# First rows in longer DMA rows, more places for the first weights, and the weight sums T1, T2, T3 made by GpSimd

## The edit

1. The own two blocks of rows come from a new input `x_own`, in which both tiles stand side by side for each slice of the contraction. Their loads are two of 512 columns (2 KB a row of SBUF) and one of 1024 columns (4 KB), where before there were four of 512 columns. Tile 2, the second half of `akav` and the first piece of `aq` come in one load of 4 KB rows each instead of two loads of 2 KB rows. The early loads of rows and weights are 11 instead of 15. The order of the akav unit changes with it.
2. Four more places (`q_t`, `k_t`, `v_own`, `biased`) take pieces of weights and rows early on, nine places for the first nine pieces instead of five.
3. The sums T1, T2 and T3 go from four VectorE operations a quarter to five on GpSimd, since GpSimd multiplies by the gain and sums in separate operations.
4. Orders change: `scale_p1(0)` goes ahead of `t4_high(3)` and `keep_p167` ahead of `left_high("P5")`, of a square and of `w_out_high(2)` on ScalarE; three `t4_low` go ahead of `t4_make(3)` on VectorE; `spread_rho(1)` ahead of P6(0) on TensorE.

```diff
-for _piece, _ks in ((("w", 1, 0), (0, 1)), (("x", 0), (0, 1, 2, 3)), (("x", 1), (0, 1, 2, 3)), (("w", 1, 0), (2, 3)),
-                    (("x", 2), (0, 1, 2, 3)), (("w", 1, 1), (4, 5)), (("x", 0), (4, 5, 6, 7)),
-                    (("x", 1), (4, 5, 6, 7)), (("w", 1, 1), (6, 7)), (("x", 2), (4, 5, 6, 7)), (("w", 0, 0), (0,)),
-                    (("w", 0, 0), (1,)), (("w", 0, 1), (2, 3)), (("w", 0, 2), (4, 5)), (("w", 0, 3), (6, 7))):
-    FIRST_STEPS += [(_piece, _ks)] if _piece[0] == "x" else [(_piece, (_k,)) for _k in _ks]
+for _piece, _ks, _per in ((("w", 1, 0), (0, 1), 1), (("o",), (0, 1), 2), (("w", 1, 0), (2, 3), 1), (("o",), (2, 3), 2),
+                          (("x", 2), (0, 1, 2, 3, 4, 5, 6, 7), 4), (("w", 1, 1), (4, 5, 6, 7), 1),
+                          (("o",), (4, 5, 6, 7), 2), (("w", 0, 0), (0, 1), 1), (("w", 0, 1), (2, 3), 1),
+                          (("w", 0, 2), (4, 5), 1), (("w", 0, 3), (6, 7), 1)):
+    FIRST_STEPS += [(_piece, _ks[_i:_i + _per]) for _i in range(0, len(_ks), _per)]
...
-AKAV_TURNS = [(0, (0, 1)), (1, (0, 1)), (0, (2, 3)), (1, (2, 3)), (2, (0, 1, 2, 3)), (0, (4, 5)), (1, (4, 5)),
-              (0, (6, 7)), (1, (6, 7)), (2, (4, 5, 6, 7))]
+AKAV_TURNS = [(0, (0, 1)), (1, (0, 1)), (0, (2, 3)), (1, (2, 3)), (2, range(KT)), (0, (4, 5)), (1, (4, 5)),
+              (0, (6, 7)), (1, (6, 7))]
...
-HOMES = STAGES + 2
-HOME = [(3, 0, 1, 2, 4)[n % HOMES] for n in range(20)] + [3, 0, 1, 4, 2, 0]
+HOMES = STAGES + 6
+HOME = [3, 7, 8, 0, 1, 5, 6, 2, 4] + [(3, 0, 1, 2, 4)[n % 5] for n in range(12)] + [1, 2, 4, 0, 1]
...
-            return stage[:, HOME[n], :] if HOME[n] < STAGES else flat(kv_sb[:, HOMES - 1 - HOME[n], :, :])
+            if HOME[n] < STAGES:
+                return stage[:, HOME[n], :]
+            return flat({3: kv_sb[:, 1, :, :], 4: kv_sb[:, 0, :, :], 5: q_t[:, :, :], 6: k_t[:, :, :],
+                         7: v_own[:, :, :], 8: biased[:, :, :]}[HOME[n]])
...
                 if j == 0:
-                    sp.wait_ge(first_lo, last_step(("w", 1, 1)))
+                    sp.wait_ge(split_lo, nth_split(("w", 2, 3)))
...
+            def t_make(j):
+                k1, v1, v2 = t_pair[j][:, 0:SEC], t_pair[j][:, SEC:DM], t_late[j]
+                pool.wait_ge(t_pair_in[j], 16)
+                nc.gpsimd.tensor_scalar(t_pair[j], t_pair[j], gain[:, j:j + 1], None, ALU.mult).then_inc(t_gained, 1)
+                pool.wait_ge(t_late_in[j], 16)
+                nc.gpsimd.tensor_scalar(v2, v2, gain[:, HALF_KT + j:HALF_KT + j + 1], None,
+                                        ALU.mult).then_inc(t_gained, 1)
+                pool.wait_ge(t_gained, 2 * j + 2)
+                nc.gpsimd.tensor_tensor(k1, k1, v1, ALU.subtract).then_inc(t1_made, 1)
+                nc.gpsimd.tensor_tensor(v1, v2, v1, ALU.subtract).then_inc(t3_made, 1)
+                pool.wait_ge(t1_made, j + 1)
+                pool.wait_ge(t3_made, j + 1)
+                nc.gpsimd.tensor_tensor(v2, v2, k1, ALU.add).then_inc(t2_made, 1)
...
             for n in range(SLOTS):
+                if n == 3:
+                    t_make(0)
+                    t_make(1)
+                elif n in (4, 5):
+                    t_make(n - 2)
                 pool.wait_ge(var_ready, n + 1)
...
                 else:
                     plain_state(1)
+                    spread_rho(1)
...
                 product(nth_product("P6", s) - 1)
-                if s == 0:
-                    spread_rho(1)
...
+            scale_p1(0)
             t4_high(3)
-            scale_p1(0)
...
+                if late:
+                    w_out_high(2)
+
+                keep_p167(s)
                 if nxt:
                     left_high("P5", s + 1)
                 if s + 2 < PAIRS:
                     x_square(chunk_b(s + 2))
-                if late:
-                    w_out_high(2)
-
-                keep_p167(s)
...
-            def t_make(j):
-                k1, v1, v2 = t_pair[j][:, 0:SEC], t_pair[j][:, SEC:DM], t_late[j]
-                g1, g2 = gain[:, j:j + 1], gain[:, HALF_KT + j:HALF_KT + j + 1]
-                dve.wait_ge(t_pair_in[j], 16)
-                nc.vector.tensor_scalar(v1, v1, g1, None, ALU.mult).then_inc(t_gained, 1)
-                dve.wait_ge(t_gained, j + 1)
-                nc.vector.scalar_tensor_tensor(out=k1, in0=k1, scalar=g1, in1=v1, op0=ALU.mult,
-                                               op1=ALU.subtract).then_inc(t1_made, 1)
-                dve.wait_ge(t_late_in[j], 16)
-                nc.vector.scalar_tensor_tensor(out=v1, in0=v2, scalar=g2, in1=v1, op0=ALU.mult,
-                                               op1=ALU.subtract).then_inc(t3_made, 1)
-                dve.wait_ge(t1_made, j + 1)
-                nc.vector.scalar_tensor_tensor(out=v2, in0=v2, scalar=g2, in1=k1, op0=ALU.mult,
-                                               op1=ALU.add).then_inc(t2_made, 1)
...
-            t_make(3)
             keep_turned(5)
             t_low(3)
...
+            for j in range(3):
+                t4_low(j)
             t4_make(3)
-            for j in range(HALF_KT):
-                t4_low(j)
             scale_a(1, 0)
+            t4_low(3)
```

## The computation

```python
h = rms_norm(x, g_pre)                       # x: 2048 x 1024, float32
proj = h @ w_in                              # 1024 -> 3328 columns
rq, rk, rv, rg, aq, ak, av, ag = split(proj) # 512 512 512 512 512 128 128 512
ret = retention(rq, rk, rv) * silu(rg)       # 4 heads of 128, chunks of 128 rows, a state of decayed k^T v
att = sliding_window(aq, ak, av) * silu(ag)  # 8 query heads, 2 kv heads of 64, window 128, ALiBi, sinks
out = concat([ret, att]) @ w_out             # 1024 -> 1024
x = x + rms_norm(out, g_post)
```

## Where the time went without the edit

| | |
|---|---|
| time of the profiled execution | 304.04 us |
| span of its slowest core (core 4) | 302.2 us (cores: 297.8 to 302.2) |
| TensorE busy | 285.4 us (94%) |
| VectorE busy | 196.2 us (65%) |
| ScalarE busy | 143.7 us (48%) |
| GpSimd busy | 12.9 us (4%), 25 instructions |
| VectorE busy from 75 to 112 us | 31.65 of 37.00 us |
| first matmul of the akav unit / of the aq unit | 6.89 us / 19.27 us |
| a matmul of the akav unit in an unbroken run (22 at 14.60 us) | 3.27 / 22 = 0.149 us |
| load of `w(0, 3)` lands (SyncE's issue at 11.17 us) | about 23.1 us |
| T sums of quarter 3 on VectorE, from 95.42 us | 0.48, 0.75, 0.75, 0.75 us |
| T sums of quarter 3, both parts split | 100.8 us |

### Profiler output for the unedited kernel

How to read it: one execution, slowest core, us unless ns; L and a number is a source line. 1 busy time by engine, 2 the same in 40 slices (tenths; PEclk the granted TensorE clock), 3 DMA queues, 4 the chain that set the end, 5 groups by cost and what they waited for, 6 DMA issues and landing times.

```text
span 302.2 us, 4826 instructions; the slowest of 8 cores (297.8 to 302.2 us)
## 1 busy us (share of the span) xinstructions
PE 285.4 (94%) x1411; PEld 237.9 (79%) x1411; DVE 196.2 (65%) x393; ACT 143.7 (48%) x291; POOL 12.9 (4%) x25
## 2 busy tenths in 40 slices
PE   6899989999999999787999999999999999999992
PEld 6898767778888888565888888888888888789881
DVE  2577569479989788348458638747945852827643
ACT  4566599596465333247327327506513634224030
POOL 0000100000000100001001001000100000000100
PEclk9999999999999999799999999999999999999998
DMA  5999866964886624043323303311103103642303
GB/s 148 247 335 310 265 203 189 322 231 169 258 276 233 181 99 139 0 140 105 106 69 105 107 35 105 105 70 36 38 35 89 52 5 138 204 123 82 147 0 139
DMA packets 15576, 42.62 MB, mean 141 GB/s; under 512 B 1984, under 2 KB 2112, under 8 KB 15552
## 3 DMA queue, kind: packets, MB, share of 16 engines
q1 hardware_dynamic: 15408, 42.32, 44.2%
q10 hardware_dynamic: 144, 0.00, 0.0%
HBM read 41.27 MB, written 1.05 MB: 140 GB/s over the span
## 4 chain that ended last, share of the span: by engine, by line
PE 53%; DVE 15%; DMA 11%; ACT 8%; issue 8%; SPq 3%; POOL 1%; DVEq 1%; ACTq 0%; POOLq 0%
PE proj L780 34%; PE proj L884 7%; DMA kv_sb<-w_blocks 5%; DVE w_sb L1271 4%; PE ps_state L719 4%; DMA stage<-w_blocks 3%; SPq L508 3%; ACT w_sb L1001 3%; PE proj L827 2%; DMA stage<-x_turned 1%; ACT w_sb L1010 1%; DMA biased<-w_k_late 1%; ACT x_sb L1075 1%; PE ps_pair L796 1%; PE ps_pair L800 1%
## 5 line engine op out<-in xcount | busy, mean ns | idle before, releaser
L780 PE MATMUL proj<-w_sb,x_sb 128*128 128x512 f32 x504 | 123.3, 399 | 5.3 <-ACT tok L1086 2.1
L780 PEld LDWEIGHTS proj<-w_sb,x_sb 128*128 128x128 f32 x504 | 93.8, 190 | 25.4 <-issue 6.5
L655 PE MATMUL proj<-w_sb,x_sb 128*128 128x512 f32 x336 | 79.7, 393 | 2.2 <-DVE w_sb L1271 2.0
L655 PEld LDWEIGHTS proj<-w_sb,x_sb 128*128 128x128 f32 x336 | 62.1, 188 | 16.7 <-issue 4.0
L1410 DVE TENSOR_TENSOR x_sb<-stage,x_sb 128x512 fp32r<-128x512 f32 x30 | 20.6, 685 | 33.1 <-ACT x_sb L1075 33.0
L1075 ACT CAST x_sb<-stage 128x512 fp32r<-128x512 f32 x30 | 18.6, 622 | 32.5 <-PE proj L780 23.0
L1271 DVE SCALAR_TENSOR_TENSOR w_sb<-stage,gain,w_sb 128x512 fp32r<-128x512 f32 x22 | 15.4, 748 | 6.3 <-ACT w_sb L1001 6.3
L634 POOL TENSOR_TENSOR rs<-zs,minus_half 128x1 f32<-128x1 f32 x16 | 9.5, 600 | 203.6 <-DVE zs L1342 203.6
L1001 ACT ACTIVATE w_sb<-stage,gain 128x512 fp32r<-128x512 f32 x22 | 14.5, 716 | 5.6 <-DMA stage<-w_blocks 5.6
L992 ACT ACTIVATE stage<-stage 128x1024 f32<-128x1024 f32 x13 | 13.8, 1064 | 2.9 <-DMA stage<-x_rows 2.9
L1094 ACT COPY tok<-proj 128x512 f32<-128x512 f32 x6 | 3.5, 586 | 24.4 <-PE proj L780 24.4
(11 more groups left out here) (175 smaller groups left out, 361.0 us busy)
## 6 DMA issues: line engine op xcount, KB each, us to landing
stage<-x_rows SPq DMA_DIRECT2D x16, 512.0 KB, 4.7
stage<-x_turned SPq DMA_DIRECT2D x30, 256.0 KB, 3.1
stage<-w_blocks SPq DMA_DIRECT2D x11, 512.0 KB, 7.7
kv_sb<-w_blocks SPq DMA_DIRECT2D x8, 512.0 KB, 4.7
stage<-w_out_att SPq DMA_DIRECT2D x4, 512.0 KB, 3.8
stage<-w_out_ret SPq DMA_DIRECT2D x4, 512.0 KB, 4.2
biased<-w_pairs SPq DMA_DIRECT2D x3, 512.0 KB, 7.5
gates<-w_blocks SPq DMA_DIRECT2D x2, 512.0 KB, 12.3
```

What stands on the lines that cost most here:

```text
L655: mm = nc.tensor.matmul(bank[:, 0:width], rows(xp, k), w_part(b, wp, k), start=(first and k == ks[0] and xp + wp == 0), stop=(last and k = ...
L780: mm = nc.tensor.matmul(bank[:, :], left(g, xp)[:, k, :], w_sb[:, RIGHT_SLOT[p], wp, k, :], start=(p in ("P1", "P5", "P2") and k == 0 and ...
```

## Forecast, written ahead of the run

TensorE was taken to bound the kernel, busy 285.4 of 302.2 us. Gains of 1.5 + 1 + 2.1 + 1.7 + 1 = 7.3 us at most were taken as 5.7 us, giving 298.0 us, range 293.5 to 302.0.

## Timing with the edit

Change in run time: +3.2%.

The changed kernel takes 313.25 us (median of 4 runs, 312.84 to 313.59), the kernel before 303.1 us beside it (4 runs). The ratio is 1.0316, with a 95% interval of 1.0284 to 1.0348: slower by 3.2% (10.2 us between the medians), where 298.0 us had been forecast. In the profiled execution the cores span 306.7 to 312.0 us (mean 308.9), before 297.8 to 302.2 us (mean 299.9).

The account below looks back on a forecast made before the run.

Parts of the forecast that it names:

- only makes room: VectorE, mostly 75 to 112 us: losing four operations a quarter, 10.9 us in all, makes room for the other gains.
- GpSimd's time for them: Sums T1 to T3 on GpSimd: about twice VectorE's 2.7 us, 5.5 us a quarter, with its loads early enough.
- The way to a loss: GpSimd at 8.2 us a quarter or more, sums and P1(0) 4 to 5 us late: 306 us; chance of slower 0.09.
- VectorE's share of 86% from 75 to 112 us: VectorE's busy share in the stretch where most of the 10.9 us of removed operations lay.
- About 2 us were to be won at the front: Akav unit at the start: 4 KB rows cut loads from 8.1 to 6.0 us; the unit gives back at most 1.7.
- TensorE's waits for low parts of weights: Units after the akav unit: 2.0 us of waits; four more places start loads earlier, worth about 1 us.
- P6(0)'s wait for `scale_p1`: First pair: 2.1 us of waiting behind t4_high(3) and t4_make(3); the new order removes it.
- the low clock behind it: After P6(0)'s wait: granted clock of 0.79 over 8 us, another 1.7 us likely saved.
- the waits for `keep_p167`: TensorE's wait for keep_p167, 2.0 us, should halve under the new orders, saving 1 us.

## Review

### Why the prediction was wrong

The forecast was 298.0 us with a range of 293.5 to 302.0 us; the time was 313.25 us, on the other side, and beyond the 306 us named for that side.

- **The main cause, and the step that failed: moving the sums T1, T2 and T3 off VectorE "only makes room", and GpSimd's time for them, put at 5.5 us a quarter, would be early enough.** GpSimd took 8.5 to 9.65 us a quarter against VectorE's 2.7, and the quarters are a chain, since each shares its places with another or waits for its weights, and the high and low parts, the T4 loads and the first pair hang on it. The last sum came at 110.3 us in place of 98.1 us, and the first product of the pairs, P1(0), at 120.8 us in place of 113.6 on average over the cores. With the sums back on VectorE and all else of the change kept, the kernel took 302.35 us, ratio 0.9963 to the kernel before; with the sums on GpSimd and nothing else changed, 315.47 us, ratio 1.0405. With GpSimd's two multiplications a quarter left out and its three sums kept, the ratio was 1.0016: the time of the operations did it, not the hand-overs, which with the three sums cost about 0.5%. Some of that time came from GpSimd and VectorE slowing each other, which no run took apart; but quarter 3 took 8.5 us beside an idle VectorE.
- **How GpSimd's price was guessed.** The factor of two was set with no row behind it and laid on the 2.7 us of VectorE's four operations. GpSimd has five, as the multiplications no longer ride along with the sums: one of 128x1024 at 2.85 us and one of 128x512 at 1.56 us stand in place of a 0.48 us one. These 4.4 us are more than half of a quarter. The Trainium skill, in "GPSIMD Engine Reference", section 3.1, gives a two-input add of 2048 columns as 1.96 times slower on GpSimd than on VectorE. The trace agrees for the sums: 1.29 us for 512 columns on GpSimd against 0.69 us for a plain subtraction of two inputs on VectorE, 1.9 times, and 1.7 times against the 0.75 us of VectorE's fused operation. The multiplication of 512 columns is 3.2 times slower here (1.56 against 0.48 us).
- **The way to a loss was named, its size was too small.** The forecast had, as the less likely case, 8.2 us a quarter and sums 4 to 5 us late, 306 us. The quarters took a little more, but the lateness was 12.2 us: quarter 1 took 9.65 us and was done 3.3 us late though it began early, quarter 2 added 3.0 us and quarter 3 5.9 us. Quarter 3 stood behind a power for the norms that waited for VectorE until 101.2 us, with GpSimd idle for 3.1 us. With quarter 3 ahead of that power the ratio fell from 1.0316 to 1.0217. Left out, too, was what stands behind the T weights in VectorE's program: the rows of the plain chunks, for which TensorE waited 1.56 and 2.38 us, and TensorE's clock after the second wait, 0.83 over 10 us on the slowest core, where 24 matmuls took 7.30 us in place of 5.7; four of the eight cores show that, the others keep 1.00.
- **VectorE's share of 86% from 75 to 112 us was read as a load to be relieved.** It was enough: TensorE had no wait in that stretch. In the changed kernel VectorE is busy for 14.56 us of those 37 and TensorE loses nearly 4.
- **About 2 us were to be won at the front by loads in longer rows: the rate rose, the time did not fall.** With the new start (longer rows, 11 early loads, nine places) alone the loads moved 324 GB/s from 7.5 to 15 us in place of 260, but the akav unit began 0.7 us and the aq unit 0.9 us later, and the kernel took 304.54 us, ratio 1.0037. A higher rate of the loads was taken for an earlier start of their users, and was not one. That more places would shorten TensorE's waits for low parts of weights, worth about 1 us, was right and near in size: the wait fell from 1.5 us on average to 0.75.
- **The new orders were to save P6(0)'s wait for `scale_p1`, 2.1 us, the low clock behind it, 1.7 us, and 1 us of the waits for `keep_p167`: the waits were right, the clock and the sum were not.** These figures are those of the slowest core; on average P6(0) waited 1.5 us, and seven of the eight cores had a clock of 1.00 behind it. With the new orders alone the wait for `scale_p1` went, that for `keep_p167` fell from 2.2 us on average to 0.4, and the end of the first pair came 3.0 us earlier. But TensorE then waited for the scale of the next pair (`diag`), on the slowest core 2.2 us at once, with 12 matmuls in 4.52 us in place of 3.0 behind it, and 1.5 us in three later pairs, and the later pairs gave 2.2 us back. Which of the orders makes these waits was not tried apart. The kernel took 301.52 us, ratio 0.9944, a gain of 1.7 us where up to 4.8 were counted.

### What to carry to other kernels

An engine with slack is not a free place for work: ask what waits for the result, write down the chain from it to the critical engine, and price each operation from a row of the target engine at that shape, or give it a wide range when there is none. A fused operation that has to be split on the other engine adds to the price before any difference in speed: here two multiplications, 4.4 us of a quarter's 8.5. What is read from the slowest core alone is checked on the others before it is counted. A high busy share on an engine that makes nobody wait is no cost, and a wait taken away in one place must be followed to the next thing in the same queue.

### What the runs showed of the hardware

GpSimd and VectorE slowed each other. While GpSimd worked on quarter 0 (55.15 to 64.55 us), VectorE's operations for low parts of weights, 0.74 us each, took up to 1.78 us, where in the kernel before none of the 40 took over 0.753 us. GpSimd's multiplication of 128x1024 took 2.85 us next to an idle VectorE (at 101.76 us), but 4.00 us at 77.23 us, where VectorE had two of these operations under way until 78.6 us. The line of VectorE's low parts from 50 to 68 us in the changed kernel (durations min, median, max in ns):

```profile
L1304 DVE SCALAR_TENSOR_TENSOR w_sb<-stage,gain,w_sb x9: 739/742/1216, 53.3 to 67.7; 128x512 fp32r<-128x512 f32 x9
L1304 DVE SCALAR_TENSOR_TENSOR w_sb<-kv_sb,gain,w_sb x6: 740/748/1779, 51.9 to 65.7; 128x512 fp32r<-128x512 f32 x6
```

The change takes 4 x 2.7 = 10.9 us of operations off VectorE, but its busy time falls only from 196.2 to 189.5 us, 6.7 us; longer operations of this kind would explain the rest, which was not tried apart. The Trainium skill, in "SBUF — State Buffer", section "Who interferes with whom", says that a VectorE instruction with two inputs in SBUF contends with a GpSimd instruction that reads SBUF; these have two such inputs, and the maxima above agree with that.

The granted clock of TensorE fell behind some waits and not behind others of the same length. From 7.5 to 15 us in the changed kernel it is 0.62 on core 3, whose akav unit waited 2.6 us for its first rows, and 1.00 on core 0, which waited 2.9 us. Behind the wait for the second plain chunk, 2.2 to 2.4 us on every core, it is 0.83 to 0.88 from 99 to 109 us on cores 0 to 3 and 1.00 on cores 4 to 7; 24 matmuls took 7.2 to 7.3 us and 5.7 us.
